# A latent-attention projection stage with its mean squares kept by tokens in four columns per tile

## Chip, core and metric

The kernel runs on one core of one Trainium2 chip. The metric is device time in microseconds (us) of one execution, and less is better. Three runs of the kernel before took 2449.38, 2453.59 and 2454.74 us; their median is 2453.59 us.

## What is computed

The program computes two transformer blocks on 256 tokens of width 1024 in float32. The change lies in the latent attention (MLA) of the second block, where queries and keys of 8 heads with 96 features each are projected, normed and turned by the rotary embedding:

```python
def mla_mixer(c_q, c_kv, k_rope, cq_norm, ckv_norm, w_uq, w_ukv, q_norm, k_norm):
    q = (rms_norm_2(c_q, cq_norm) @ w_uq).reshape(B, S, H, dn + dr)
    kv = (rms_norm_2(c_kv, ckv_norm) @ w_ukv).reshape(B, S, H, dn + dv)
    k = jnp.concatenate([kv[..., :dn], jnp.broadcast_to(k_rope[:, :, None, :], (B, S, H, dr))], axis=-1)
    v = kv[..., dn:]
    q = rms_norm_2(q, q_norm)
    k = rms_norm_2(k, k_norm)
    q = jnp.concatenate([q[..., :dn], rope(q[..., dn:], pos)], axis=-1)
    k = jnp.concatenate([k[..., :dn], rope(k[..., dn:], pos)], axis=-1)
    return causal_block_attention(q, k, v).reshape(B, S, H * dv)
```

`rms_norm_2` divides each token's vector by the root of its mean square plus 1e-6 and multiplies by a gain for each feature. Here B = 1, S = 256, H = 8, dn = 64 and dr = 32.

## The kernel before

The program is a sequence of blocks, with a barrier of the engines between them; each engine runs its own list of instructions inside a block, and semaphores order them. `nsa_mla_mixer` (L2392) is the mixer of the second block. After `latent_norm` it calls `project_stage` (L2531) on eight tiles, then a short block for the values (`product_stage`, its matmuls are L2535), then `attention_stage`. Activations lie with features on partitions and tokens along the free dimension.

A tile here is two heads of 96 features: 96 partitions by 512 columns, the 256 tokens of one head and then of the other. Tiles 0 to 3 are queries, tiles 4 to 7 are keys. For tile i, `project_stage` (L384) does the following.

1. TensorE multiplies into bank i % 3: for a query tile four float32 matmuls of 256 columns (L2513), for a key tile two with 64 output features (L2522) and two 32 by 32 that copy the shared rotary key (L2523). Each float32 matmul shows as two records.
2. ScalarE squares the 96 by 512 tile into scratch (L466).
3. TensorE multiplies the squares by a 96 by 96 matrix of ones (L439). This sums over features, and every one of the 96 rows of the result holds the same sum for its token.
4. ScalarE takes the root of the mean plus epsilon, on 96 by 512 (L473).
5. VectorE takes the reciprocal on 96 by 512 (L490), then multiplies product, gain and reciprocal into the tile (L497, `tile_normed`).
6. TensorE multiplies the normed tile by a 96 by 96 rotation (L449), and VectorE makes the rotary embedding in three passes of 96 by 512 (L509, L512, L514, `rope_done`).

The order on each engine is written out by hand, as a software pipeline over i. TensorE at step i: product of tile i, sums of tile i - 1, rotation of tile i - 3. ScalarE: squares of i, root of i - 1. VectorE: reciprocal and norm of i, rotary passes of i - 2. The product of tile i waits for the norm of tile i - 3, since they share a bank:

```python
                if i >= 3:
                    pe.wait_ge(*m.tile_normed.at(i - 2))
                tiles[i]["multiply"](pe, m.bank[i % 3]).then_inc(m.product_ready.sem, 1)
```

No DMA is issued inside the stage. The next load, of the output weights, is issued in the values' block that follows.

Three other places serve as sources of durations below. `attention_stage` transposes 128 by 128 blocks of probabilities by matmuls against an identity (L603). `ada_fold` (L1912) multiplies a 128 by 128 stationary operand by two columns, four times at a go, and `ada_rows` (L1892) runs 512-column matmuls with 32 output rows.

Of the kernel before, what the change touches and what calls it, by code (L numbers as in the profile page):

```python
# [9 lines left out]
ALU = mybir.AluOpType  # L10
ACT = mybir.ActivationFunctionType
# [3 lines left out]
P = 128  # L15
D = 1024
KT = D // P
TOK = 256
TT = 2 * TOK
# [10 lines left out]
MLA_QK, MLA_NOPE, MLA_ROPE = 96, 64, 32  # L30
# [78 lines left out]
class Machine:  # L109


    def __init__(self, nc, stack, dram):
# [5 lines left out]
        def signal(name):  # L118
            return Signal(stack.enter_context(nc.semaphore(name)))
# [15 lines left out]
        self.squares_ready = signal("squares_ready")  # L135
        self.sums_ready = signal("sums_ready")
        self.root_ready = signal("root_ready")
        self.tile_normed = signal("tile_normed")
        self.rope_ready = signal("rope_ready")
        self.rope_done = signal("rope_done")  # L140
# [2251 lines left out]
def nsa_mla_mixer(m):  # L2392


    nc = m.nc
    wk = m.work
    q = wk[:, 10240:11264].rearrange("p (i t) -> p i t", i=4)
# [21 lines left out]
                           out=outs[i], turn=None) for i in range(8)], [2, 4, 6, 8], m.c("ones64"), 1.0 / HEAD,  # L2419
# [6 lines left out]
    for t in range(2):  # L2426
        items.append(([], token_product(m, t, lambda k: misc(k)[:, 0:24], 24), "scalar",
                      lambda act, bank, t=t: act.activation(wk[:, 4864 + 24 * t:4888 + 24 * t], bank[:, 0:24],
                                                            ACT.Sigmoid)))
# [7 lines left out]
    for i in range(4):  # L2437
        def spread(dve, bank, i=i):

            for par in range(2):  # L2440
                a, b = half(par)
                pos = m.par[a:b, PCOL["pos"][0] + 16 * (i // 2):PCOL["pos"][0] + 16 * (i // 2) + 16]
                last = dve.tensor_tensor(blocks[a:b, i // 2, :, i % 2, :],
                                         strided(bank, a, b, par, [(2, 16), (CMP_STRIDE, N_CMP)]),
                                         pos.unsqueeze(2).to_broadcast([64, 16, N_CMP]), ALU.add)
            return last
        items.append((tile_chunks(i) and [2 + i // 2], feature_tile(m, 4 + i, TOK), "vector", spread))
# [43 lines left out]
    def take_value(g):  # L2491
        def take(dve, bank):
# [6 lines left out]
                           turn=None)], [], m.c("ones64"), 1.0 / HEAD)  # L2499
# [18 lines left out]
    def key(pair):  # L2518
        def multiply(pe, bank):
            for s in range(2):  # L2520
# [7 lines left out]
    tiles = [dict(multiply=(query if i < 4 else key)(i % 4), chunks=[0] if i == 0 else [], rows=MLA_QK, cols=TT,  # L2528
                  gain=m.p("mla_q" if i < 4 else "mla_k", rows=MLA_QK), out=(qm if i < 4 else km)[:, i % 4, :],
                  turn=mturn) for i in range(8)]  # L2530
    project_stage(m, tiles, [], m.c("ones96"), 1.0 / MLA_QK)  # L2531

    def value(t):
        def multiply(pe, bank):
# [9 lines left out]
    for t in range(2):  # L2544
        n, tokens = (t + 1) * P, slice(t * P, (t + 1) * P)
        many = 8 // (t + 1)
        for s in range(3):
            some = 8 if s == 0 else many
            for h in range(0, 8, some):
                maps, heads = [], []  # L2550
                for j in range(h, h + some):
                    g, (a, b) = j // 4, half(j)
                    if s == 0:
                        near, bias = kc[a:b, g * N_CMP:(g + 1) * N_CMP], bq[:, j, t, CMP_BLOCK - 1:TOK:CMP_STRIDE]
                        keys_of = [(0, N_CMP, vc[:, g, :])]
                    else:
                        near, bias = (ks, kw)[s - 1][a:b, g, 0:n], bq[:, j, t, 0:n]
# [8 lines left out]
        for h in range(0, 8, many):  # L2566
            maps = [dict(q=qm[:, j // 2, j % 2 * TOK + t * P:j % 2 * TOK + (t + 1) * P],
                         k=km[:, j // 2, j % 2 * TOK:j % 2 * TOK + n], n=n, bias=m.c("causal", (1 - t) * P, n),
# [8 lines left out]
def strided(bank, a, b, first, dims):  # L2577

    base = bank[a:b, first:first + 1]
    return bass.AP(base.tensor, base.offset, [base.ap[0]] + [[step, n] for step, n in dims])  # L2580


def latent_norm(m, cq, ckv):
# [97 lines left out]
def build(nc, dram):  # L2681

    with ExitStack() as stack:
# [28 lines left out]
        norm_stage(m, TOK, gains("ev_norm"), None)  # L2712
        finish_distance_bias(m)
        nsa_mla_mixer(m)
        m.close_scratch()
        out_stage(m, 2, TOK, None, heads=KT)
# [120 lines left out]
def widen(a, w):  # L2837
    out = np.zeros(a.shape[:-1] + (w,), np.float32)
    out[..., :a.shape[-1]] = a
    return out  # L2840
# [102 lines left out]
```

## Time and profile before

| | |
|---|---|
| profiled execution | 2456.78 us |
| its span, first to last instruction | 2455.0 us |
| mean granted TensorE clock | 0.933 of full speed |
| median of the three runs | 2453.59 us |
| TensorE (PE) busy | 2168.4 us, 88% |
| VectorE (DVE) busy | 1304.0 us, 53% |
| ScalarE (ACT) busy | 935.7 us, 38% |

The span is that of the program's instructions; the 1.8 us beside it lie around them. The busy shares are averages over some forty blocks with different limits. The stage of the change is 55 us of them, from 1453.4 to 1508.3 us. The granted clock has two levels: 1.00 is 2.4 GHz, 0.50 is 1.2 GHz, and a value between is a mean over a stretch that has both.

### The profile page before, as it was taken

Reading aid. Unit: us, or ns where it says so; the run is one execution under the profiler, and the core shown is the slowest. Engines: PE = TensorE matmul, PEld = TensorE weight load, DVE = VectorE, ACT = ScalarE, POOL = GpSimd, SP = SyncE. Lnnn points to the kernel's source line nnn. Section 1 sums busy time; section 2 is a strip of 40 time slices with the busy share of each in tenths; the row PEclk is TensorE's granted clock in tenths of the full one; section 3 lists DMA queues with packets and bytes.
Section 4 is the critical chain, followed back from the end, with each engine's and each line's share of the span. In section 5 each row is a group of like instructions: output and inputs, shape, how many; then the busy total and the mean of one; then the engine's idle time right before and its main releaser. Section 6 shows DMA issues by size and latency. Waiting matters only on the chain. (4 is left out here: it accounts for less than half of the span.)

```text
span 2455.0 us, 30665 instructions
## 1 busy us (share of the span) xinstructions
PE 2168.4 (88%) x11838; PEld 1720.2 (70%) x11838; DVE 1304.0 (53%) x1938; ACT 935.7 (38%) x1437; POOL 23.8 (1%) x42
## 2 busy tenths in 40 slices
PE   6899889799999978668998967989989789999998
PEld 2344357578888747437998744879979678788886
DVE  2235164455345243346763337556556377788885
ACT  2111047343133120405542114544333166666763
POOL 0300000000000000000000000000000000000000
PEclk8999899999999988779999986999999799999999
DMA  9876200122223123013553230135534178788884
GB/s 369 226 263 257 103 35 1 69 103 105 93 86 125 61 80 106 15 34 137 177 209 113 103 124 18 69 125 184 206 103 170 54 262 302 282 297 294 305 302 178
DMA packets 53078, 377.25 MB, mean 154 GB/s; under 512 B 6448, under 2 KB 9520, under 8 KB 11248
## 3 DMA queue, kind: packets, MB, share of 16 engines
q1 hardware_dynamic: 48272, 367.71, 41.8%
q0 software_dynamic: 2624, 6.04, 1.2%
q10 hardware_dynamic: 2080, 2.10, 0.3%
q8 instruction: 69, 1.13, 0.2%
q14 instruction: 33, 0.27, 0.0%
HBM read 370.84 MB, written 4.98 MB: 153 GB/s over the span
## 5 line engine op out<-in xcount | busy, mean ns | idle before, releaser
L1749 DVE TENSOR_TENSOR own_w_low<-ring,own_w_high 128x1024 fp32r<-128x1024 f32 (+1 forms) x240 | 308.7, 1327 | 50.0 <-ACT own_w_high L1681 49.9
L1681 ACT ACTIVATE own_w_high<-ring 128x1024 fp32r<-128x1024 f32 (+1 forms) x240 | 261.3, 1138 | 97.9 <-DMA ring<-in_down 41.4
L2067 PE MATMUL bank<-h_act,ring 128*128 128x256 f32 (+1 forms) x784 | 247.6, 474 | 28.7 <-PEq L337 11.6
L2067 PEld LDWEIGHTS bank<-h_act,ring 128*128 128x128 f32 x784 | 152.8, 197 | 123.4 <-issue 109.3
L789 PE MATMUL bank<-h_high_ffn,w_high_ffn 128*128 128x256 f32 x704 | 200.9, 285 | 19.1 <-DVE h_low_ffn L939 19.1
L490 DVE RECIPROCAL scr<-scr 128x512 f32<-128x512 f32 (+3 forms) x39 | 108.4, 2780 | 178.2 <-ACT scr L473 178.2
L782 DVE TENSOR_TENSOR w_low_ffn<-ring,w_high_ffn 128x1024 fp32r<-128x1024 f32 (+1 forms) x120 | 159.2, 1328 | 79.5 <-ACT w_high_ffn L779 79.5
L790 PE MATMUL bank<-h_low_ffn,w_high_ffn 128*128 128x256 f32 x704 | 200.6, 285 | 0.0
L791 PE MATMUL bank<-h_high_ffn,w_low_ffn 128*128 128x256 f32 x704 | 200.5, 285 | 0.0
L779 ACT ACTIVATE w_high_ffn<-ring 128x1024 fp32r<-128x1024 f32 (+1 forms) x120 | 136.8, 1141 | 153.8 <-PE bank L791 148.0
L789 PE MATMUL bank<-h_high_wide,w_high_wide 128*128 128x512 f32 x352 | 137.8, 391 | 14.6 <-DVE h_low_wide L1121 14.6
L789 PEld LDWEIGHTS bank<-h_high_ffn,w_high_ffn 128*128 128x128 f32 x704 | 136.6, 194 | 19.8 <-DVE w_low_ffn L782 19.8
L1549 PE MATMUL bank<-own_w_high,own_x_high 128*128 128x512 f32 (+1 forms) x384 | 147.7, 385 | 0.9 <-DVE own_w_low L1749 0.9
L1550 PE MATMUL bank<-own_w_high,own_x_low 128*128 128x512 f32 (+1 forms) x384 | 143.1, 373 | 0.0
L1551 PE MATMUL bank<-own_w_low,own_x_high 128*128 128x512 f32 (+1 forms) x384 | 143.0, 373 | 0.0
L790 PE MATMUL bank<-h_low_wide,w_high_wide 128*128 128x512 f32 x352 | 137.6, 391 | 0.0
L791 PE MATMUL bank<-h_high_wide,w_low_wide 128*128 128x512 f32 x352 | 137.4, 390 | 0.0
L790 PEld LDWEIGHTS bank<-h_low_ffn,w_high_ffn 128*128 128x128 f32 x704 | 136.7, 194 | 0.0
L791 PEld LDWEIGHTS bank<-h_high_ffn,w_low_ffn 128*128 128x128 f32 x704 | 136.6, 194 | 0.0
L779 ACT ACTIVATE w_high_wide<-ring 128x1024 fp32r<-128x1024 f32 (+1 forms) x60 | 68.5, 1143 | 134.2 <-PE bank L791 133.9
L789 PE MATMUL bank<-y_high_ffn,w_high_ffn 128*128 128x256 f32 x352 | 99.6, 283 | 0.0
L790 PE MATMUL bank<-y_low_ffn,w_high_ffn 128*128 128x256 f32 x352 | 99.6, 283 | 0.0
(332 smaller groups left out, 4412.3 us busy)
## 6 DMA issues: line engine op xcount, KB each, us to landing
ring<-in_up SPq DMA_DIRECT2D x132, 1024.0 KB, 4.9
ring<-in_down SPq DMA_DIRECT2D x48, 1408.0 KB, 6.4
work<-in_ada SPq DMA_DIRECT2D x26, 1024.0 KB, 14.9
ada_more<-in_ada SPq DMA_DIRECT2D x22, 1024.0 KB, 7.7
ring<-in_in_e SPq DMA_DIRECT2D x12, 1024.0 KB, 11.2
ring<-in_in_c SPq DMA_DIRECT2D x12, 1024.0 KB, 4.8
ring<-in_up0a SPq DMA_DIRECT2D x11, 1024.0 KB, 4.8
ring<-in_up0b SPq DMA_DIRECT2D x11, 1024.0 KB, 5.1
```

The costliest lines, as they stand in the source:

```text
L490: m.vstep.step(dve, dve.reciprocal(rstd[0:r, b, 0:w], root[0:r, b, 0:w]))
L779: return act.activation(self.w_high[:, u % UNITS, 0:self.width], self.raw(u), ACT.Copy)
L782: return dve.tensor_tensor(self.w_low[:, u % UNITS, 0:self.width], self.raw(u), self.w_high[:, u % UNITS, 0:self.width].bitcast(F32), ALU. ...
L789: pe.matmul(out, self.w_high[:, b, w], high, start=start, stop=False)
L790: pe.matmul(out, self.w_high[:, b, w], low, start=False, stop=False)
L791: return pe.matmul(out, self.w_low[:, b, w], high, start=False, stop=stop)
L1549: pe.matmul(out, high, w_high, start=start, stop=False)
L1550: pe.matmul(out, low, w_high, start=False, stop=False)
L1551: return pe.matmul(out, high, w_low, start=False, stop=stop)
L1681: act.activation(s.w_high[:, c % BUFFERS, a * w:(a + 1) * w], m.slot(c)[:, a * w:(a + 1) * w], ACT.Copy)\
L1749: dve.tensor_tensor(s.w_low[:, c % BUFFERS, a * w:(a + 1) * w], m.slot(c)[:, a * w:(a + 1) * w], s.w_high[:, c % BUFFERS, a * w:(a + 1) * ...
L2067: last = pe.matmul(bank[:, 0:tokens], w[:, j * P:(j + 1) * P], m.h[:, j, 0:tokens], start=(j == 0), stop=(j == KT - 1))
```

## The change

The eight tiles go through a function of their own, `packed_project_stage`, in place of `project_stage`. The sums over features are made the other way around: the squares are the stationary operand, 96 by 128 tokens at a time, and a single column of ones is moved through, so that the sums of 512 tokens land as 128 partitions by 4 columns. Root and reciprocal run on these 128 by 4. To get them back over the 96 features, TensorE transposes each column, repeated 96 times by a broadcast, against the identity (four matmuls of 128 columns, `widen`), and ScalarE copies the 96 by 512 result from its bank to scratch (`spread`), from where VectorE's norm reads it. Product, squares, rotation and rotary passes are as before.

```diff
-    project_stage(m, tiles, [], m.c("ones96"), 1.0 / MLA_QK)
+    packed_project_stage(m, tiles, MLA_QK)
...
+def packed_project_stage(m, tiles, head):
...
+            def sums(i):
+                pe.wait_ge(*m.squares_ready.at(i + 1))
+                if i >= 1:
+                    pe.wait_ge(*m.root_ready.at(i))
+                for j in range(TT // P):
+                    last = pe.matmul(sums_bank[:, j:j + 1], sq[0:head, i % 2, j * P:(j + 1) * P], ones,
+                                     start=True, stop=True)
+                last.then_inc(m.sums_ready.sem, 1)
+
+            def widen(i):
+                pe.wait_ge(*m.rstd_ready.at(i + 1))
+                if i >= 2:
+                    pe.wait_ge(*m.rstd_copied.at(i - 1))
+                for j in range(TT // P):
+                    last = pe.transpose(wide_bank(i)[0:head, j * P:(j + 1) * P],
+                                        part(rstd, i)[:, j:j + 1].to_broadcast([P, head]), m.c("ident"))
+                last.then_inc(m.rstd_wide.sem, 1)
...
+            for i in range(n + 3):
+                if i < n:
+                    for k in tiles[i]["chunks"]:
+                        m.wait_chunk(pe, k)
+                    if i >= 3:
+                        pe.wait_ge(*m.tile_normed.at(i - 2))
+                    tiles[i]["multiply"](pe, m.bank[i % 3]).then_inc(m.product_ready.sem, 1)
+                if 2 <= i < n + 2:
+                    widen(i - 2)
+                if 1 <= i <= n:
+                    sums(i - 1)
+                if i >= 3 and i - 3 in nth:
+                    rope(i - 3)
...
+            for i in range(n + 2):
+                if i < n:
+                    act.wait_ge(*m.product_ready.at(i + 1))
+                    if i >= 2:
+                        act.wait_ge(*m.sums_ready.at(i - 1))
+                    act.activation(sq[0:head, i % 2, 0:TT], m.bank[i % 3][0:head, :],
+                                   ACT.Square).then_inc(m.squares_ready.sem, 1)
+                if i >= 2:
+                    act.wait_ge(*m.rstd_wide.at(i - 1))
+                    if i >= 4:
+                        act.wait_ge(*m.tile_normed.at(i - 3))
+                    act.activation(spread[:, i % 2, :], wide_bank(i - 2)[0:head, :], ACT.Copy)\
+                       .then_inc(m.rstd_copied.sem, 1)
+                if 1 <= i <= n:
+                    act.wait_ge(*m.sums_ready.at(i))
+                    if i >= 3:
+                        act.wait_ge(*m.rstd_ready.at(i - 2))
+                    act.activation(part(root, i - 1), sums_bank[:, 0:TT // P], ACT.Sqrt,
+                                   bias=m.c("eps"), scale=1.0 / head).then_inc(m.root_ready.sem, 1)
...
+            def inverse(i):
+                dve.wait_ge(*m.root_ready.at(i + 1))
+                if i >= 2:
+                    dve.wait_ge(*m.rstd_wide.at(i - 1))
+                dve.reciprocal(part(rstd, i), part(root, i)).then_inc(m.rstd_ready.sem, 1)
+
+            def norm(i):
+                t = tiles[i]
+                dve.wait_ge(*m.rstd_copied.at(i + 1))
+                dve.scalar_tensor_tensor(out=t["out"], in0=m.bank[i % 3][0:head, :], scalar=t["gain"],
+                                         in1=spread[:, i % 2, :], op0=ALU.mult, op1=ALU.mult)\
+                   .then_inc(m.tile_normed.sem, 1)
...
+            for i in range(n + 3):
+                if 1 <= i <= n:
+                    norm(i - 1)
+                if i < n:
+                    inverse(i)
+                if i >= 3 and i - 3 in nth:
+                    turn(i - 3)
```

On TensorE, in the middle of the key tiles, one step of the pipeline before the change is this (names are out<-moving,stationary; `work` and `con` hold activations and constants, `scr` the scratch):

```order
L2522 MATMUL bank<-work,ring 64x256 [waits tile_normed]
L2523 MATMUL bank<-work,con 32x256
L2522 MATMUL bank<-work,ring 64x256
L2523 MATMUL bank<-work,con 32x256
L439 MATMUL bank<-scr,con 96x512 [waits root_ready,squares_ready]
L449 MATMUL bank<-work,con 96x512 [waits rope_done,tile_normed]
```

And the same step with the change:

```order
L2525 MATMUL bank<-work,ring 64x256 [waits tile_normed]
L2526 MATMUL bank<-work,con 32x256
L2525 MATMUL bank<-work,ring 64x256
L2526 MATMUL bank<-work,con 32x256
L2618 MATMUL bank<-con,scr 96x128 [waits rstd_copied,rstd_ready]
L2618 MATMUL bank<-con,scr 96x128 x3
L2609 MATMUL bank<-con,scr 128x1 [waits root_ready,squares_ready]
L2609 MATMUL bank<-con,scr 128x1 x3
L2627 MATMUL bank<-work,con 96x512 [waits rope_done,tile_normed]
```

The one matmul of 512 columns that summed (L439) is gone; four transposes of an earlier tile (L2618) and four one-column sums (L2609) stand between product and rotation.

On VectorE, one step before the change, in the middle of the stage:

```order
L490 RECIPROCAL scr<-scr 96x512 [waits root_ready]
L497 SCALAR_TENSOR_TENSOR work<-bank,par,scr 96x512 [waits vector_step]
L509 TENSOR_TENSOR scr<-bank,con 96x512 [waits rope_ready]
L512 TENSOR_TENSOR work<-work,con 96x512
L514 TENSOR_TENSOR work<-work,scr 96x512 [waits vector_step]
```

And with the change:

```order
L2677 SCALAR_TENSOR_TENSOR work<-bank,par,scr 96x512 [waits rstd_copied]
L2672 RECIPROCAL scr<-scr 128x4 [waits rstd_wide,root_ready]
L2688 TENSOR_TENSOR scr<-bank,con 96x512 [waits rope_ready]
L2690 TENSOR_TENSOR work<-work,con 96x512
L2691 TENSOR_TENSOR work<-work,scr 96x512 [waits vector_step]
```

The norm now comes ahead of the reciprocal of the next tile and waits for ScalarE's copy; the reciprocal is of 128 by 4, and the rotary passes are those of a tile one step older.

## Rows read from the trace of the kernel before

**Rows 1.** Busy us by stretch: PE, PEld, DVE, ACT, POOL; then granted clock, DMA.

```profile
28.60:37.20 8.60, 8.37 (x40) 4.12 (x40) 3.94 (x8) 1.19 (x2) 0.00 (x0) 0.56 1.01 424
1456.40:1468.40 12.00, 9.31 (x34) 5.13 (x32) 8.14 (x5) 4.42 (x7) 0.00 (x0) 1.00 0.00 0
1468.40:1480.30 11.90, 10.20 (x31) 3.08 (x32) 11.76 (x11) 2.55 (x4) 0.00 (x0) 1.00 0.00 0
1480.30:1493.90 13.60, 13.60 (x20) 3.71 (x19) 13.46 (x11) 2.55 (x4) 0.00 (x0) 0.50 0.01 1
1526.00:1562.00 36.00, 36.00 (x306) 33.20 (x305) 20.92 (x100) 27.82 (x102) 0.00 (x0) 1.00 0.01 1
```

**Rows 2.** Timeline of VectorE in the stage: start us, us, engine, line, operation.

```profile
1472.33 0.68 DVE L509 TENSOR_TENSOR scr<-bank,con 96x512 f32<-96x512 f32 x1
...
1474.24 3.34 DVE L490 RECIPROCAL scr<-scr 96x512 f32<-96x512 f32 x1
...
1480.21 3.34 DVE L490 RECIPROCAL scr<-scr 96x512 f32<-96x512 f32 x1
...
1507.63 0.69 DVE L514 TENSOR_TENSOR work<-work,scr 96x512 f32<-96x512 f32 x1
```

**Rows 3.** Timeline of TensorE in the stage.

```profile
1458.41 1.02 PE L439 MATMUL bank<-scr,con 96*96 96x512 f32 x2
...
1464.38 1.97 PE L2513 MATMUL bank<-work,ring 128*96 128x256 f32 x8 [2.35 <-DVE work L497]
1466.18 1.02 PE L439 MATMUL bank<-scr,con 96*96 96x512 f32 x2
1467.04 1.02 PE L449 MATMUL bank<-work,con 96*96 96x512 f32 x2
...
1472.55 0.65 PE L2522 MATMUL bank<-work,ring 128*64 128x256 f32 x2
...
1474.79 1.10 PE L439 MATMUL bank<-scr,con 96*96 96x512 f32 x2
...
1484.64 1.11 PE L2522 MATMUL bank<-work,ring 128*64 128x256 f32 x2
...
1488.70 2.02 PE L439 MATMUL bank<-scr,con 96*96 96x512 f32 x2
1490.52 1.92 PE L449 MATMUL bank<-work,con 96*96 96x512 f32 x2
```

**Rows 4.** Timeline of TensorE in the attention behind the stage, transposes L603 and what follows.

```profile
1520.66 1.89 PE L603 MATMUL bank<-con,scr 128*15 128x128 f32 x8
1522.34 3.06 PE L623 MATMUL bank<-work 96*128 96x128 f32 x16
...
1529.12 1.09 PE L603 MATMUL bank<-con,scr 128*128 128x128 f32 x8
1530.05 1.90 PE L613 MATMUL bank<-work,scr 128*128 128x64 f32 x16
```

**Rows 5.** Timeline of TensorE in the first stages, two-column matmuls L1912 and what follows.

```profile
29.60 1.86 PE L1912 MATMUL bank<-con,ada_rows 128*128 128x2 f32 x8
31.39 1.93 PE L1892 MATMUL bank<-work,silu_c_rows 128*32 128x512 f32 x8
...
111.09 0.95 PE L1912 MATMUL bank<-con,ada_rows 128*128 128x2 f32 x8
111.97 1.92 PE L1892 MATMUL bank<-work,silu_c_rows 128*32 128x512 f32 x16
```

**Rows 6.** Groups by line and shape: count, busy us, mean ns, idle before.

```profile
L497 DVE SCALAR_TENSOR_TENSOR work<-bank,par,scr 96x512 f32<-96x512 f32 x8 | 6.0, 747 | 0.3
L466 ACT ACTIVATE scr<-bank 96x512 f32<-96x512 f32 x8 | 4.7, 593 | 29.1 <-PE bank L2523 14.8 <-PE bank L2513 14.3
L473 ACT ACTIVATE scr<-bank,con 128x30 f32<-128x30 f32 x1 | 0.3, 287 | 0.0
L726 DVE RECIPROCAL scr<-scr 128x4 f32<-128x4 f32 x4 | 0.7, 172 | 0.0
```

More of the change, by code:

```diff
@@ L137, in __init__ @@
         self.root_ready = signal("root_ready")
+        self.rstd_ready = signal("rstd_ready")
+        self.rstd_wide = signal("rstd_wide")
+        self.rstd_copied = signal("rstd_copied")
         self.tile_normed = signal("tile_normed")
@@ L2580, in strided, with _, rope, turn @@
     return bass.AP(base.tensor, base.offset, [base.ap[0]] + [[step, n] for step, n in dims])
+def packed_project_stage(m, tiles, head):
+    nc = m.nc
+    n = len(tiles)
+    sq = m.scr[:, 0:2 * TT].rearrange("p (b t) -> p b t", b=2)
+    root, rstd = m.scr[:, 2 * TT:2 * TT + 16], m.scr[:, 2 * TT + 16:2 * TT + 32]
+    side = m.scr[:, 6 * TT:8 * TT].rearrange("p (b t) -> p b t", b=2)
+    spread = m.scr[0:head, 8 * TT:10 * TT].rearrange("p (b t) -> p b t", b=2)
+    turned = [i for i in range(n) if tiles[i]["turn"]]
+    nth = {i: k for k, i in enumerate(turned)}
+    ones = m.c("ones", rows=head)[:, 0:1]
+    sums_bank, wide_bank, rope_bank = m.bank[3], lambda i: m.bank[(4, 7)[i % 2]], lambda q: m.bank[5 + q % 2]
+    part = lambda ap, i: ap[:, i % 2 * 8:i % 2 * 8 + TT // P]
+    with nc.Block(no_gpsimd_drain=True) as block:
+        @block.tensor
+        def _(pe):
+            def sums(i):
[14 more added lines that the diff above has]
+                last.then_inc(m.rstd_wide.sem, 1)
+            def rope(i):
+                t, q = tiles[i], nth[i]
+                pe.wait_ge(*m.tile_normed.at(i + 1))
+                if q >= 2:
+                    pe.wait_ge(*m.rope_done.at(q - 1))
+                pe.matmul(rope_bank(q)[0:head, 0:TT], t["turn"][0], t["out"], start=True, stop=True)\
+                  .then_inc(m.rope_ready.sem, 1)
+            for i in range(n + 3):
[11 more added lines that the diff above has]
+                    rope(i - 3)
+        @block.scalar
+        def _(act):
+            for i in range(n + 2):
[17 more added lines that the diff above has]
+                                   bias=m.c("eps"), scale=1.0 / head).then_inc(m.root_ready.sem, 1)
+        @block.vector
+        def _(dve):
+            def inverse(i):
[9 more added lines that the diff above has]
+                   .then_inc(m.tile_normed.sem, 1)
+            def turn(i):
+                t, q = tiles[i], nth[i]
+                _, cos, sin, w = t["turn"]
+                r, g = head, w // TOK
+                dve.wait_ge(*m.rope_ready.at(q + 1))
+                three = lambda ap: ap.rearrange("p (g t) -> p g t", g=g)
+                wide = lambda ap: ap[0:r, :].unsqueeze(1).to_broadcast([r, g, TOK])
+                dve.tensor_tensor(three(side[0:r, q % 2, 0:w]), three(rope_bank(q)[0:r, 0:w]), wide(sin), ALU.mult)
+                x = t["out"]
+                m.vstep.step(dve, dve.tensor_tensor(three(x), three(x), wide(cos), ALU.mult))
+                dve.tensor_tensor(x, x, side[0:r, q % 2, 0:w], ALU.add).then_inc(m.rope_done.sem, 1)
+            for i in range(n + 3):
[5 more added lines that the diff above has]
+                    turn(i - 3)
+    for signal in (m.product_ready, m.squares_ready, m.sums_ready, m.root_ready, m.rstd_ready, m.rstd_wide,
+                   m.rstd_copied, m.tile_normed):
+        signal.advance(n)
+    m.rope_ready.advance(len(turned))
+    m.rope_done.advance(len(turned))
```

## The prediction

> **What bounds the kernel now.** The page comes first: it gives TensorE 88% of the span and VectorE 53%, but these are averages over some forty blocks, and the change touches one block of 55 us. So the second view is the table of stretches. From 1468.4 to 1480.3 us VectorE is busy for 11.76 of 11.90 us, and from 1480.3 to 1493.9 for 13.46 of 13.60, while ScalarE is busy for a fifth of it [rows 1]. The third is VectorE's timeline: the reciprocals of two following tiles start at 1474.24 and 1480.21, so a tile takes 5.97 us, of which the reciprocal alone is 3.34 and the three rotary passes (1472.33 to 1474.24) 1.91 [rows 2]; the norm takes 0.75 [rows 6]. VectorE bounds the stage, and its last rotary pass ends at 1507.63 + 0.69 = 1508.3 us [rows 2]. The fourth view is the granted clock beside TensorE's work. It is 1.00 over the query tiles and the first keys and 0.50 from 1480.3 to 1493.9, though TensorE is busy there without a gap, 13.60 of 13.60 us [rows 1]. In that stretch a step of TensorE is longer than VectorE's 5.97: the product starts at 1484.64, the sums at 1488.70 and the rotation at 1490.52 [rows 3], so product and sums alone take 5.88. That shows little in the end time now, because products run ahead and VectorE has a backlog.
>
> **The change, part by part.** I call the pieces of TensorE's step M (product), W (transposes), S (sums), R (rotation), and price each by the distance from its start to the start of the next piece.
>
> VectorE loses eight reciprocals of 3.34 us and gets eight of 128 by 4, for which a row has 0.17 [rows 2, 6]. Its step becomes 0.75 + 0.17 + 1.91 = 2.8 us. It stops being the bound.
>
> ScalarE's root of 96 by 512 becomes one of 128 by 4; the nearest row, 128 by 30, has 0.29, and I take that as the upper end, with 0.17 as on VectorE for the lower. It gets one copy of 96 by 512 out of a bank, priced as the square pass of the same shape, 0.59 [rows 6]. Its step is 0.59 + 0.59 + 0.29 = 1.5 us, hidden beside TensorE; only its place in the chain counts.
>
> TensorE, at the full level: M of a query tile is 1.80 (1464.38 to 1466.18), M of a key tile 2.24 (1472.55 to 1474.79), R is 0.86, read from the matmul of the same shape (1466.18 to 1467.04) [rows 3]. W is four transposes; the attention's four take 0.92 (1529.12 to 1530.05) and land after 1.09 [rows 4]. Their stationary operand is 128 wide where this one is 96, and here it is one column repeated; no row shows a repeated one, so I bound it by nothing gained below and by the 1.09 above, and take 0.92. S is four one-column matmuls; four two-column ones take 0.88 (111.09 to 111.97) and land after 0.95 [rows 5]; the loaded weights are as many and only the columns halve, so half of it is the low end, 0.95 the high one, and I take 0.88, the row's own. The removed S of 512 columns was 0.86. So a key step is 2.24 + 0.92 + 0.88 + 0.86 = 4.90 us and a query step 4.46.
>
> TensorE, at the half level: M of a key is 4.06 (1484.64 to 1488.70), R 1.82 (1488.70 to 1490.52, same shape) [rows 3], W 1.68 (1520.66 to 1522.34) [rows 4], S 1.79 (29.60 to 31.39) [rows 5]. A key step is 9.35 us.
>
> The added waits form a loop: the product of tile i + 3 waits for the norm of i, and that norm now stands behind W and ScalarE's copy. In a key step at full level that is M 2.24, W until it lands 1.09, copy 0.59, norm 0.75, together 4.67, just inside TensorE's 4.90. TensorE's queue is therefore the new bound at either level. No DMA is moved: the next load is issued after the stage and moves with its end.
>
> Start. The first sums still start at 1458.41 [rows 3] and land at 1459.4. Root and reciprocal give 1459.8; TensorE meanwhile runs the third product from 1459.3 to 1461.1, then W lands at 1462.2, the copy ends at 1462.8 and the first norm at 1463.5. One query step later, at 1468.0, the first key product starts, where it starts now (the backlog of reciprocals begins only then). All that is won or lost, is so over the four key tiles.
>
> Keys at full level: four steps of 4.90 reach 1487.6. Then W, S and R of the leftover tiles take 2.66 (1490.3), the last W lands 1.09 later, copy and norm take 1.34 (1492.7), and three tiles of rotary passes 3 x 1.91: 1498.4, that is **9.9 us earlier** than 1508.3.
>
> Keys at half level from the first one: four steps of 9.35 reach 1505.4. W, S, R take 5.29, the last W some 1.9, copy and norm 1.34, one tile's passes 1.91, the last rotation 2.02, its passes 1.91: 1519.8, **11.5 later**. If the level falls one step into the keys (1472.9), three half steps and the same tail of 14.4 end at 1515.4, **7.1 later**.
>
> So the clock decides, and I choose by the stretches. It is full over the queries, and I expect that there with the change too, since W comes on top of the same products. In the keys before, full level lasted while 96 by 512 sums stood between the narrow products; it fell behind a stretch of key products, and gap-free work of keys, sums and rotations ran for 13.6 us at half [rows 1]. The change takes the 96 by 512 sums out and puts in one-column matmuls, whose like ran from 28.6 to 37.2 among the narrow L1892 with TensorE busy 8.37 of 8.60 us at a mean clock of 0.56 [rows 1, 5]. Against that stand the transposes: the attention has them by the dozen and holds 1.00 from 1526 to 1562 [rows 1, 4], though beside large matmuls. The Trainium skill's page "TensorE: Matmul & The Clock Gate", section "Part 4: PE-mode transpose", says that transposes do not count as work for the full clock; by it the level would fall with the first key, 11.5 us later, and by the rows it may hold longer. The attention's 1.00 neither needs that rule nor refutes it, as no row has transposes alone.
>
> I forecast that the clock falls as the keys begin, between the two ends of 7.1 and 11.5, and take **9 us slower**. The profiled execution, 2456.78 us, would be 2465.8; the median of the runs is 3.19 lower, and I predict 2462.6 us.
>
> **Rivals.**
>
> *The clock holds through the keys* (the other side). TensorE then has no idle time from 1464 to 1490, where before it waited for VectorE (2.35 us ahead of a product [rows 3]), and the transposes fill the place of the sums. The end comes 9.9 us earlier: 2443.7. For it speaks that the keys from 1468.4 to 1480.3 ran at 1.00, against it the 13.60 of 13.60 at 0.50 [rows 1]. The same page of the Trainium skill, in "Why this matters for your kernels", advises leaving TensorE no idle gaps between bursts, or the clock drops; by that the rival is right. The trace disagrees in part: there the clock stayed at half with no gap. This decides if the level lasts to 1482 or beyond.
>
> *The clock falls midway.* From the third key (1477.8), two half steps and the tail end at 1510.9, 2.6 later; from the fourth (1482.7), at 1506.5, 1.9 earlier. Before, the fall was at 1480.3 [rows 1]. Time 2451.7 to 2456.2, no change that can be told.
>
> *The chain, not TensorE, sets the step.* It is within 0.23 us of it; if each hand-over costs 0.1 more than I read, four steps lose under 1 us. This shifts every case little and has no chance of its own.
>
> **How the numbers follow.** Chances: falls as the keys begin 0.48, holds 0.30, falls midway 0.22. About 0.2% of the time, 4.9 us, is what a measurement of this kernel can tell from no change. Of the midway case I count 0.02 as faster, 0.03 as slower and 0.17 within. That gives faster 0.32, same 0.17, slower 0.51. The forecast's own range is 2459 to 2467: 7.1 to 11.5 on the median, with 2 us either way for the unknown W and S (S at its low end would give 4.5 us back over five half steps, which I hold for unlikely) and for the moment at which the attention gets its full clock. The whole range reaches to the holding case, 2444, since the cases of both signs share most of the chance: 2444 to 2467.
>
> **What would show it.** Right: reciprocals of 128 by 4 near 0.17 us, no 3.34 left in the stage; TensorE gap-free in the keys; granted clock at 0.50 from about 1470 on; W near 1.7 and S near 1.8; end at 1515 to 1520. Wrong: 1.00 up to 1487 and an end near 1498 (holding), or a fall near 1480 (midway). If W is far from 0.92 at full or 1.68 at half, the price of the repeated operand was wrong; if ScalarE's copy ends well ahead of the norm, or TensorE idles ahead of products, the chain is the bound and not its queue.

## The result and the profile after

The kernel got faster, by about half a per cent. In the comparison made first, the median fell from 2449.65 us (six runs, 2445.96 to 2454.74) to 2438.51 us (six runs, 2435.45 to 2440.14); the two medians stand as 0.9955, and the ratio that the comparison gives over its runs is 0.9939, with a 95% interval of 0.9921 to 0.9958. A second comparison on another occasion gave 0.9934 (0.9913 to 0.9955). The predicted 2462.6 us had the wrong sign, and 2438.51 lies under the low end of the range, 2444. Of that distance 3.94 us lie in the kernel before: the forecast counted from the 2453.59 us of its three runs, and the median of the six is 2449.65.

The profiled execution after took 2435.45 us, with a span of 2433.7 us at a mean granted clock of 0.939. The profiled execution before (2456.78 us) was longer than all six runs beside it, so the difference of the two spans, 21 us, is too much. Lining up VectorE's instructions of both traces shows where it lies. The stage begins 0.61 us later and takes 44.09 us in place of 54.84 (1454.08 to 1498.17 against 1453.47 to 1508.32): 10.75 us. At the output projection behind the attention (the pass L1246 at 1571.44 us before, the same pass, L1249, at 1559.03 after) 13.0 us are gained, counted from the start of the stage. Another 8.9 us come in the 880 us behind that, where both kernels have the same instructions; the stage does not explain them, and I leave them out.

The first view of the changed kernel is the stage's groups of instructions by line: busy time, mean of one in ns, and idle time of the engine ahead of them with what ended it.

```profile
L2609 PE MATMUL bank<-con,scr 96*128 96x1 f32 x64 | 7.6, 240 | 0.0
L2677 DVE SCALAR_TENSOR_TENSOR work<-bank,par,scr 96x512 f32<-96x512 f32 x8 | 6.0, 746 | 15.6 <-ACT scr L2657 15.6
L2618 PE MATMUL bank<-con,scr 128*96 128x128 f32 x32 | 5.4, 296 | 0.0
L2657 ACT ACTIVATE scr<-bank 96x512 f32<-96x512 f32 x8 | 4.7, 591 | 4.3 <-PE bank L2618 4.3
L2663 ACT ACTIVATE scr<-bank,con 128x4 f32<-128x4 f32 x8 | 2.1, 264 | 1.5 <-PE bank L2609 1.2
L2672 DVE RECIPROCAL scr<-scr 128x4 f32<-128x4 f32 x8 | 1.3, 165 | 6.6 <-ACT scr L2663 6.6
```

Eight reciprocals take 1.3 us where eight of 3.34 took 26.7 [rows 2]. VectorE now sits idle for 15.6 us of the stage ahead of its norms, so it no longer bounds it. Note also the counts: 64 records for 32 sums, two each, but 32 records for 32 transposes, one each.

The stretches of the same kernel, with the columns of [rows 1]:

```profile
1457.00:1467.80 10.80, 10.07 (x61) 7.75 (x60) 1.84 (x5) 4.13 (x9) 0.00 (x0) 1.00 0.01 2
1467.80:1485.90 18.10, 18.10 (x90) 8.69 (x90) 9.04 (x18) 5.70 (x12) 0.00 (x0) 1.00 0.00 0
1487.70:1498.20 10.50, 6.63 (x10) 2.00 (x10) 9.06 (x15) 0.59 (x1) 0.00 (x0) 0.50 0.00 0
```

The second row is the four key steps. TensorE is busy without a gap there, as it was before from 1480.3 to 1493.9, but at 1.00 where that was 0.50 [rows 1]. The level falls only at 1487.7, in the tail. One key step on the timeline of all engines (start, duration, in brackets the idle time and its releaser):

```profile
1467.79 0.65 PE L2525 MATMUL bank<-work,ring 128*64 128x256 f32 x2
...
1470.03 0.64 PE L2618 MATMUL bank<-con,scr 128*96 128x128 f32 x4
...
1470.14 0.59 ACT L2651 ACTIVATE scr<-bank 96x512 f32<-96x512 f32 x1 [2.92 <-PE bank L2526]
...
1470.51 0.95 PE L2609 MATMUL bank<-con,scr 96*128 96x1 f32 x8
1470.71 0.59 ACT L2657 ACTIVATE scr<-bank 96x512 f32<-96x512 f32 x1
...
1471.32 1.08 PE L2627 MATMUL bank<-work,con 96*96 96x512 f32 x2
1471.33 0.75 DVE L2677 SCALAR_TENSOR_TENSOR work<-bank,par,scr 96x512 f32<-96x512 f32 x1 [3.66 <-ACT scr L2657]
...
1472.33 0.65 PE L2525 MATMUL bank<-work,ring 128*64 128x256 f32 x2
...
1476.86 0.65 PE L2525 MATMUL bank<-work,ring 128*64 128x256 f32 x2
```

By the distances between starts the step is M 2.24 + W 0.48 + S 0.81 + R 1.01 = 4.54 us, and the next ones (1472.33, 1476.86, 1481.40) repeat it. The norm that the next product needs ends at 1471.33 + 0.75 = 1472.08, 0.25 us ahead of that product, so TensorE's queue and not the norm starts it. ScalarE squares the new product first (L2651) and copies the spread reciprocals right behind that (L2657).

### The profile page after: what moved, and what is told of

Read it like the earlier page. It is cut to its first block and busy times, and to the rows that moved or that the text cites. A ratio compares the mean times of both kernels' runs of the same rounds, so it can differ in the third digit from the quotient of the medians.

```text
span 2433.7 us, 30852 instructions
## 1 busy us (share of the span) xinstructions
PE 2158.2 (89%) x11918; PEld 1720.1 (71%) x11918; DVE 1277.5 (52%) x1938; ACT 936.1 (38%) x1445; POOL 23.9 (1%) x42
## 3 DMA queue, kind: packets, MB, share of 16 engines
HBM read 370.84 MB, written 4.98 MB: 154 GB/s over the span
## 5 line engine op out<-in xcount | busy, mean ns | idle before, releaser
L493 DVE RECIPROCAL scr<-scr 128x512 f32<-128x512 f32 (+2 forms) x31 | 81.7, 2636 | 171.3 <-ACT scr L476 171.3
```

The lines of the kernel that those rows point to most:

```text
L493: m.vstep.step(dve, dve.reciprocal(rstd[0:r, b, 0:w], root[0:r, b, 0:w]))
```

## The experiments

My theory after the result: VectorE's reciprocal was the whole bound; without it TensorE's queue sets the step; and the level of the clock depends on what TensorE runs in the step, so the mechanism that I forecast exists, only four one-column sums per tile are too few for it. The rivals: the chain over ScalarE's copy sets the step; any gap-free work holds the level; the transposes are what holds it. Unless said otherwise, an experiment is an edit of the changed kernel, timed once, with one run of the kernel before beside it, and each is read from one trace. The kernel before took 2456.49 us beside the first four, 2450.70 beside the next four and 2448.64 beside the two with fewer transposes.

**Transposes twice.**

```diff
-                for j in range(TT // P):
+                for j in 2 * list(range(TT // P)):
                     last = pe.transpose(...)
```

> Each tile's four transposes are issued twice. The stage is measured from the start of its first product to the end of its last rotary pass: 54.9 us before, 44.1 us with the change. Theory A (TensorE's queue sets the step, and the clock stays full while that queue is without gaps): a key step grows from 4.53 by the 0.46 of four transposes to 5.0 us, the stage by some 3.5 us to about 47.6, granted clock 1.00 in the keys. Theory B (vector work and the chain of waits set the step): the transposes land later by 0.46 too, but the stage grows by less than 2 us. Either way no fall of the clock is expected.

Measured: 2451.82 us, stage 45.42, key steps 4.97 us, 0.43 more than the 4.54. The level held at 1.00 from the first key product (1472.44) to 1501.8, 9.5 us past the last key step's end; in the change it was 1.8 us past (1485.94 to 1487.7). The key steps, and what follows them up to the fall:

```profile
1472.40:1492.30 19.90, 19.90 (x106) 10.45 (x106) 9.04 (x18) 5.80 (x12) 0.00 (x0) 1.00 0.00 0
1492.30:1501.80 9.50, 5.87 (x31) 3.33 (x30) 9.25 (x16) 1.45 (x3) 0.00 (x0) 1.00 0.00 0
```

More transposes did not bring the level down. The key step grew as theory A has it, but the stage grew by 1.33 us and not by 3.5, which by itself would be theory B's sign (less than 2). The three distances between key products add 1.30 us (14.91 in place of 13.61) and the queries 0.83, while the part from the last key product to the end is 0.80 shorter (15.97 in place of 16.77), at 1.00 nearly to its end. So the steps speak for TensorE's queue, and the level in the tail took a part of the growth back.

**Sums twice.**

```diff
-                for j in range(TT // P):
+                for j in 2 * list(range(TT // P)):
                     last = pe.matmul(sums_bank[:, j:j + 1], ...)
```

> Each tile's four one-column sums are issued twice. Theory A (gap-free queue keeps the full clock): a key step grows from 4.53 by 0.81 to 5.3 us, the stage by some 6 us to about 50, granted clock 1.00 in the keys. Theory C (the forecast's: one-column work beside narrow key products brings the clock down, gaps or none): the clock is 0.50 from some place in the keys on, a step there is over 8 us and the stage 55 us or more.

Measured: 2469.01 us, stage 69.55, key steps 9.27, 10.15 and 10.15 us. The keys start at 1468.38 and the level falls at 1469.4, as I had forecast for the change itself. The stretches of this kernel, same columns, first the queries, then the keys:

```profile
1459.00:1468.40 9.40, 9.40 (x65) 7.69 (x65) 2.03 (x5) 2.94 (x7) 0.00 (x0) 1.00 0.01 2
1470.00:1488.00 18.00, 18.00 (x57) 10.31 (x56) 5.15 (x10) 2.90 (x6) 0.00 (x0) 0.50 0.00 0
```

The same eight sums are run in a query step at 1.00, and TensorE has no gap in either stretch. So it is not a gap that brings the level down here. The extra sums are the only edit, and with four sums in each step the level lasted through the keys, so the fall needs them. But it came in the first key product, before any sum of a key step had run: what TensorE did ahead of it were query steps with eight sums each and 1.0 us of the narrow product. How much either of them counts, this run does not tell.

**The spreading by plain matmuls.**

```diff
-                    last = pe.transpose(wide_bank(i)[0:head, j * P:(j + 1) * P],
-                                        part(rstd, i)[:, j:j + 1].to_broadcast([P, head]), m.c("ident"))
+                    last = pe.matmul(wide_bank(i)[0:head, j * P:(j + 1) * P],
+                                     part(rstd, i)[:, j:j + 1].to_broadcast([P, head]), m.c("ident"),
+                                     start=True, stop=True)
```

> The four transposes become ordinary float32 matmuls with the same operands. If an ordinary matmul of 128 columns is two records and costs twice the transpose (0.92 for 0.46 us), the stage grows by some 3.5 us to about 47.6 as with the transposes issued twice, clock 1.00. If it costs the same, the stage stays at 44.1.

Measured: 2444.02 us, stage 45.58, key steps 5.01 us, level 1.00 to 1498.8. The step grew by 0.47 us as expected for a doubled price; the stage grew by 1.5 us in place of 3.5, with the tail at full level as in the run before. The four matmuls show as eight records and take 0.95 us up to the sums:

```profile
1476.73 1.11 PE L2618 MATMUL bank<-con,scr 128*96 128x128 f32 x8
1477.68 0.95 PE L2609 MATMUL bank<-con,scr 96*128 96x1 f32 x8
```

So a transpose of this shape is half a float32 matmul, and the 0.92 of my sum was the price of eight.

**The wide reciprocal put back into the chain.** An unread one of 96 by 512 stands ahead of each norm.

```diff
+                m.vstep.step(dve, dve.reciprocal(unused, spread[:, i % 2, :]))
                 dve.scalar_tensor_tensor(out=t["out"], ...)
```

> A reciprocal of 96 by 512 whose result nobody reads is put back on VectorE ahead of each norm; TensorE and ScalarE do what they do with the change. VectorE's step is then 0.75 + 3.34 + 0.17 + 1.91 = 6.1 us and bounds the stage again. Theory A: TensorE waits over 1 us in each step and the clock falls in the keys, as it did before; stage some 54 to 58 us. Theory C (what TensorE does decides, not its gaps): the clock is full through the keys as with the change, stage about 53 to 54 us.

Measured: 2493.44 us, stage 80.11, key steps 10.00 us; the level was 0.50 from 1468.4 to 1471.8 and again from 1475.2 on, ahead of the first key product (1477.22). This was a design that missed: the reciprocal stands between the copy and the norm, so it lengthened the loop from product to norm instead of loading VectorE beside it. TensorE waited 3.16 us ahead of the first key product. It shows what that loop costs when it decides, but not whether VectorE's load alone would do it.

**The kernel before without its reciprocal**, in this stage alone; its norm multiplies by the root.

```diff
-                    m.vstep.step(dve, dve.reciprocal(rstd[0:r, b, 0:w], root[0:r, b, 0:w]))
+                    if inverse:
+                        m.vstep.step(dve, dve.reciprocal(rstd[0:r, b, 0:w], root[0:r, b, 0:w]))
...
-                                                        scalar=t["gain"], in1=rstd[0:r, b, 0:w],
+                                                        scalar=t["gain"],
+                                                        in1=(rstd if inverse else root)[0:r, b, 0:w],
...
-    project_stage(m, tiles, [], m.c("ones96"), 1.0 / MLA_QK)
+    project_stage(m, tiles, [], m.c("ones96"), 1.0 / MLA_QK, inverse=False)
```

> The kernel before with the eight reciprocals of 96 by 512 left out: the norm multiplies by the root itself. The 96 by 512 sums and roots stay. Theory A (VectorE's reciprocal was all that bounded the stage): the norm is free of it, TensorE's key step of 2.24 + 0.86 + 0.86 = 4.0 us bounds, the stage takes some 40 to 42 us, less than the 44.1 with the change, and the granted clock is 1.00 in the keys. If the packed sums or the transposes themselves gave a part of the gain, the stage stays above 44 us.

Measured: 2437.90 us, stage 37.85, key steps 4.13 us, level 1.00 through the keys (to 1487.3; the keys run from 1465.58 to 1482.1):

```profile
1465.60:1482.00 16.40, 16.40 (x50) 5.01 (x50) 10.47 (x16) 5.08 (x8) 0.00 (x0) 1.00 0.01 1
```

The stage is shorter than the 40 to 42 us expected. So the reciprocal alone was the bound: without it the old form is 17.0 us shorter than before (54.84 - 37.85). The packed form gets 10.75 of these; the other 6.2 are what its own transposes, sums and copy cost, with the tail at half level. The fall inside the keys of the kernel before came with the reciprocals too: the same products with the old sums hold 1.00 here, in gap-free steps of 4.13 us.

**Six sums in place of four.**

```diff
-                for j in range(TT // P):
+                for j in (0, 1, 0, 1, 2, 3):
                     last = pe.matmul(sums_bank[:, j:j + 1], ...)
```

> Six one-column sums for each tile instead of four (two are done twice). A key step at full clock is then 4.53 + 0.40 = 4.94 us, as long as with eight transposes (4.97), where the clock held. Theory C (what TensorE does in a step sets the clock, and one-column work lowers it): the clock falls within the keys, and the stage takes over 48 us. Theory D (a queue without gaps keeps the clock until it is far longer than VectorE's work): the clock holds and the stage takes 45 to 46 us.

Measured: 2448.54 us, stage 57.74, key steps 4.98, 6.03 and 9.30 us; the level falls at 1478.6, in the second key step. The timeline of TensorE around the fall:

```profile
1475.35 0.61 PE L2526 MATMUL bank<-work,con 32*32 32x256 f32 x2
1475.89 0.65 PE L2525 MATMUL bank<-work,ring 128*64 128x256 f32 x2
1476.47 0.61 PE L2526 MATMUL bank<-work,con 32*32 32x256 f32 x2
1477.02 0.64 PE L2618 MATMUL bank<-con,scr 128*96 128x128 f32 x4
1477.49 1.52 PE L2609 MATMUL bank<-con,scr 96*128 96x1 f32 x12
1478.87 2.00 PE L2627 MATMUL bank<-work,con 96*96 96x512 f32 x2
1480.80 1.12 PE L2525 MATMUL bank<-work,ring 128*64 128x256 f32 x2
```

There is no gap; the rotation is the first whole piece at double length. This is the sharpest pair: steps of 4.97 us with extra transposes hold the level, a step of 4.98 us with extra one-column sums is followed by one that loses it. With two more sums per tile the stage is longer than before the change (57.74 against 54.84 us). The pair also says what sets the step: the two sums stand outside the loop from product to norm (in this kernel the norm ends at 1474.08 and the product starts at 1474.77), and yet the step grows by 0.44 us. So TensorE's queue sets it.

**The wide reciprocal beside the chain.** An unread one, of constants, behind the small one.

```diff
                 dve.reciprocal(part(rstd, i), part(root, i)).then_inc(m.rstd_ready.sem, 1)
+                m.vstep.step(dve, dve.reciprocal(unused, wide_source))
```

> The unread reciprocal of 96 by 512 is put on VectorE behind the packed reciprocal, outside the chain from product to norm, and reads constants. VectorE's step is 6.1 us, TensorE's 4.53 at full clock, so TensorE waits some 1.5 us in each step while its work is that of the change. Theory A (gaps bring the clock down): 0.50 within the keys, steps of 8 us or more, stage over 58 us. Theory E (VectorE's 3.34 us were the whole difference, and the clock stays up with gaps): step 6.1 us, stage 53 to 55 us.

Measured: 2457.35 us, stage 60.04, key steps 4.54, 7.25 and 8.45 us; the level falls at 1479.4. Here VectorE's load decides as it did before, and TensorE waits for it:

```profile
1466.46 1.97 PE L2516 MATMUL bank<-work,ring 128*96 128x256 f32 x8 [1.55 <-DVE work L2680]
...
1477.82 0.95 PE L2611 MATMUL bank<-con,scr 96*128 96x1 f32 x8
...
1480.43 1.99 PE L2629 MATMUL bank<-work,con 96*96 96x512 f32 x2 [1.67 <-DVE work L2694]
...
1480.95 3.32 DVE L2675 RECIPROCAL scr<-con 96x512 f32<-96x512 f32 x1
```

The fall lies within the wait of 1.67 us, among the keys; the wait of 1.55 us among the queries left the level at 1.00. TensorE's work is that of the change, with four sums per tile, so here waits for VectorE are enough to lose the level, and the lower load of VectorE and the level of the clock are one gain, not two.

**Sums and transposes twice**, in both loops:

```diff
-                for j in range(TT // P):
+                for j in 2 * list(range(TT // P)):
```

> Sums and transposes are both issued twice. Sums alone brought the clock to 0.50 as the keys began, with a stage of 69.6 us; transposes alone left it full. Theory C (the mix in a step sets the clock, transposes on the one side and one-column sums on the other): the clock falls later than with the sums alone or in fewer of the steps, and the stage is shorter than 69.6 us plus eight times 0.87 us of transposes at half clock, 76.5 us. If the transposes do not count for the clock, it falls in the same place and the stage is 75 to 77 us.

Measured: 2473.14 us, stage 70.07, key steps 5.87, 10.08 and 11.01 us. The level falls at 1476.2, inside the second key step, where with doubled sums alone it fell inside the first. The extra transposes put the fall off by a step, but did not prevent it.

**One transpose, and two.** ScalarE's copy spreads their columns over the 512, so that three quarters, or half, of a tile's reciprocals are left out. With one:

```diff
-                for j in range(TT // P):
+                for j in range(1):
                     last = pe.transpose(...)
...
-                    act.activation(spread[:, i % 2, :], wide_bank(i - 2)[0:head, :], ACT.Copy)\
+                    act.activation(spread[:, i % 2, :].rearrange("p (j t) -> p j t", j=4),
+                                   wide_bank(i - 2)[0:head, 0:P].unsqueeze(1).to_broadcast([head, 4, P]), ACT.Copy)\
```

> Of the four transposes of a tile only the first is left, and ScalarE's copy spreads its 128 columns over all 512, so three quarters of the reciprocals are left out. TensorE's share that can be told from the sums is then smaller: a key step of product 2.24, one transpose 0.12, sums 0.81 and rotation 1.0 us, 4.2 us at full level. Theory A, the four transposes are what kept the level up through the keys: it falls to 0.50 inside them, before the fourth key product, steps grow towards 8 us, and the stage is 50 us or longer. Theory B, four one-column sums a tile do not bring the level down by themselves, and transposes are not needed for it: 1.00 through the keys, steps of 4.2 us, stage 41 to 43 us.

> The same with two transposes of a tile left and the copy spreading their 256 columns twice, so half of the reciprocals are left out. Key step at full level 4.3 us. Theory A: a fall inside the keys, later than with one transpose or not at all. Theory B: 1.00 through the keys, stage 42 to 43.5 us, between the run with one transpose and the 44.1 us of the change.

Measured with one: 2440.87 us, stage 42.43, steps 4.26, level 1.00 over the keys:

```profile
1467.60:1484.30 16.70, 16.70 (x76) 7.27 (x76) 8.59 (x16) 5.17 (x12) 0.00 (x0) 1.00 0.00 1
```

The fall comes at 1484.3, in the last key step's rotation and 0.3 us ahead of that step's end, where the change kept the level for 1.8 us past it. With two: 2438.09 us, stage 42.12, steps 4.32, level 1.00 to 1487.4. Theory B holds but for those 0.3 us: four sums do not bring the level down in the key steps, with four transposes or with one. The stage with one is 0.3 us longer than with two, against the order expected: its part from the last key product to the end takes 16.05 us and not 15.59, with the earlier fall, which is more than the shorter steps give. In the run with one the norm ends at 1476.03 and the next product starts at 1476.08, so here it is the loop, 4.26 us, that sets the step.

**A shorter tail and a packed norm of the latents**, timed over six runs beside six of the change itself (the kernel before: 2458.95 us, eleven runs). Of the edit, the parts in the tail and in `latent_norm`:

```diff
-                if i >= 3 and i - 3 in nth:
+                if i >= 3 and i - 3 in nth and i != n:
+                    if i == n + 1:
+                        rope(n - 3)
...
-            for i in range(3):
-                last = pe.matmul(m.bank[0][:, i // 2 * TOK:(i // 2 + 1) * TOK], m.c("ones"), sq[:, i, :],
-                                 start=(i != 1), stop=(i >= 1))
+            for j in range(2):
+                for i in range(3):
+                    last = pe.matmul(m.bank[0][:, i // 2 * 2 + j:i // 2 * 2 + j + 1], sq[:, i, j * P:(j + 1) * P],
+                                     m.c("ones")[:, 0:1], start=(i != 1), stop=(i >= 1))
...
+            for j in range(4):
+                last = pe.transpose(m.bank[1][:, j * P:(j + 1) * P], rstd[:, j:j + 1].to_broadcast([P, P]), m.c("ident"))
```

> The changed kernel once more, without an edit, on the chip and in the call of the next run, so that the two can be compared. Stage 44.1 us, key steps 4.54 us, granted clock 1.00 through the key tiles as in its first profile; ratio to the kernel before near 0.994.

> Two edits of the changed kernel that shorten what stands at the ends of the stage. In the last steps the transposes of tile 7 go ahead of the rotation of tile 5, and the last rotation gets a bank of its own, so that it does not wait for the rotary passes; and the norm of the latents ahead of the stage is packed in the same way (six one-column sums, root and reciprocal of 128 by 4, four transposes, the norm reading their bank). My theory (TensorE's queue with the chain behind its last product sets the end of the stage): the steps of the keys stay at 4.54 us, the clock stays at 1.00 through them, and the stage gets some 0.8 to 1 us shorter, 43.1 to 43.4 us. The norm of the latents loses a reciprocal of 3.35 us and some 0.3 us of root and gets about 1.3 us of small reciprocal and transposes back: 2 to 2.5 us shorter, with the start of the stage as much earlier. Together about 3 us, 0.13 % of the run, which is less than the time of this kernel can tell, so the trace decides. The rival, that the level of the clock decides the stage's length: the one-column sums or the pause ahead of the stage leave the level at 0.50 for longer at the stage's start, or the new order of the tail brings the fall before 1485 us after the start; then the stage gets 2 us or more longer than 44.1 us and the gain is used up.

Measured: the change again 2442.52 us, 0.9934 (0.9913 to 0.9955), stage 44.09, steps 4.54; the edit 2442.40 us, 0.9939 (0.9916 to 0.9961), stage 43.97, steps 4.54. No difference can be told. The traces show that both edits did their part and that the clock took most of it back. The norm of the latents, from its squares to the first product of the stage, went from 9.98 us (1449.55 to 1459.53) to 7.32 (1445.37 to 1452.69), 2.66 less. The part from the last key product to the end went from 16.77 to 15.33, 1.44 less. But the level rose 5.6 us after the stage's start in place of 2.9; counted from the squares of the latents it rose 12.9 us behind them in both, so the stage that started earlier only ran longer at 0.50. The first key product came 15.03 us after it in place of 13.70, 1.33 more. And the attention got its full level 16.2 us after the stage's end in place of 13.5. Two stretches of the edited kernel, the end of its stage and what follows up to that level:

```profile
1492.40:1495.80 3.40, 0.92 (x2) 0.06 (x1) 3.37 (x6) 0.00 (x0) 0.00 (x0) 1.00 0.00 0
1495.80:1512.90 17.10, 13.44 (x71) 9.94 (x72) 5.23 (x50) 10.54 (x45) 0.00 (x0) 0.50 0.18 63
```

The edited kernel was granted 1.00 in a stretch in which TensorE did 0.92 us of work, and 0.50 where it had 13.44. From a point ahead of the norm of the latents to the end of the attention, 0.6 us are left of the 4.1. So the level decided what the edit was worth, as the rival has it, though the sign that it named, a stage 2 us longer or more, did not come: the stage is 0.1 us shorter. The expected 3 us did not arrive. It beats the kernel before, not the change.

## Why the prediction was wrong

**The bound before** was read rightly: the run without the reciprocal shows that it alone held the stage, and the one with a reciprocal beside the chain brings the long steps back.

**The step that failed** is the forecast "that the clock falls as the keys begin". I took it from one-column matmuls whose nearest rows ran at a mean of 0.56 [rows 1, 5], and from the key stretch at 0.50 without a gap [rows 1]. In place of that the level was 1.00 through all four key steps, 18.10 of 18.10 us, and fell at 1487.7, 1.8 us behind them. The second row was misread. It has no gap, but TensorE had waited for VectorE just ahead of it, until 1.9 us before the fall at 1480.3:

```profile
1478.42 0.65 PE L2522 MATMUL bank<-work,ring 128*64 128x256 f32 x2 [1.68 <-DVE work L497]
```

The same products and sums hold 1.00 once the reciprocal is gone, and the change loses the level among its keys when VectorE makes TensorE wait. So the row spoke of waits that the change takes away, not of key products that hold no level. The first row points to a mechanism that exists: with eight sums per tile the fall comes 1.0 us after the first key product starts, with six in the second key step. But a mechanism's direction does not say how much of it is needed, and four sums per tile, 0.81 us of a step of 4.54, were not enough. The rows at 28.6 us have matmuls of 32 output rows about them, not these products; I had no row with the actual mix and gave the fall 0.48 nevertheless. The rival that the level holds, at 0.30, is what happened: predicted 9.9 us earlier, the stage is 10.75 us shorter. That the two are so near is in part luck: the keys started 0.8 us earlier than in its sum and four steps of 4.54 in place of 4.90 gave 1.4, but from the end of the last key step the stage took 12.2 us in place of 10.8, with the level at 0.50 in most of it.

**W was mis-sized.** I took 0.92 us from the attention's group of eight records [rows 4] and read them as four transposes of two records. They are eight of one. W measured 0.48, and 0.95 as plain matmuls. At half level W took 0.88 in place of 1.68 (the run with doubled sums, 1471.56 to 1472.44). The repeated column costs nothing that can be seen.

**The other terms.** M was 2.24 as read. S was 0.81, near the 0.88 taken and far from the low end 0.44: half the columns saved next to nothing. R was 1.01 where 0.86 was taken; it takes 1.00 also in the run with six sums, where the product waits for nothing else, so a product costs about 0.15 us more behind a rotation than a rotation behind the sums. W, S and R together leave the step at 4.54 against 4.90. The reciprocal of 128 by 4 took 0.165 (0.17 taken), the root 0.264 (under the upper end of 0.29), the copy 0.591 (0.59).

**The chain** was given as 4.67 against TensorE's 4.90. From product to the end of the norm it measured 4.29 (1467.79 to 1472.08), 0.25 less than the step of 4.54, so its place just inside TensorE's queue was right; both lengths had been some 0.4 too long by the same W, which stands in either. What I had not seen is that ScalarE squares the new product ahead of the copy, and this and not W's landing sets the copy's start: taking three transposes away brought the norm only 0.08 us nearer to the product (3.46 us, from 1471.82 to 1475.28, against 3.54, from 1467.79 to 1471.33).

**The start.** I had the first key product "where it starts now", at 1468.0. Counted from the stage's start, it came after 13.71 us in place of 14.95: the queries gave 1.2 us, the key steps up to the last product 2.6 (13.61 in place of 16.22), and what follows the last key product 6.9 (16.77 in place of 23.68), where the backlog of VectorE had been.

**The rules of the Trainium skill that were weighed.** The level stayed at 1.00 over 18.10 of 18.10 us of keys with transposes in each step. The Trainium skill's page "TensorE: Matmul & The Clock Gate", section "Part 4: PE-mode transpose", says that transposes do not count as work for the full clock. What I made of it, a fall at the first key, did not happen. Nor do the traces support the statement: extra transposes put the fall off (1.00 for 9.5 us past the keys in place of 1.8; a step later with doubled sums), though with three of four taken away the level still lasted nearly to the end of the keys. The same page of the Trainium skill, in "Why this matters for your kernels", advises against idle gaps between bursts, or the clock drops. The change agrees (gap-free at 1.00). The run whose level fell in a wait of 1.67 us goes the same way, though the page warns of longer gaps than that. The doubled sums show that having no gap is not enough: 18.00 of 18.00 us busy at 0.50.

## What to carry to other kernels

A reduction whose result is the same on all partitions is cheap to pack before an expensive VectorE pass and to spread again by transposes, if VectorE is the bound of that stage and TensorE has the time; price a float32 transpose by its own records, one each, not by a float32 matmul's two. A clock mechanism found in a trace needs a row with the same mix and dose before it decides a sign; without one, give both levels the same chance and let the range hold both. And when a stage gets shorter, compare the end of the stage behind it too, since the granted clock there starts from another moment and can take the gain back.

## What the runs showed of the hardware

- The granted clock followed the kind of work at equal length of a step: 4.97 us with eight transposes at 1.00, 4.98 us with six one-column sums lost it in the second step, and steps with eight sums ran at 0.50 for 18.00 us without a gap. With four sums, waits for VectorE were enough to lose it, the one among the keys 1.67 us long.
- One transpose of 128 by 96 in float32 takes 0.12 us in a row of four at the full level, a one-column float32 matmul with 96 by 128 weights 0.20, more for one column than the transpose for 128.
- Behind a stage, the same instructions took different times by where the level stood: from the stage's end to the same pass of the output projection (L1246, L1249 with the change) 60.9 us in the change, 63.1 before, and 67.6 with doubled transposes, where the level fell again from 1539.3 to 1549.6 us inside the attention. What sets those later falls stays open; none of these runs was made to tell it.
